# First stage of a hybrid decoder layer: sixteen adaLN panels divided between TensorE and VectorE in pairs

### What is the reference?

```python
mod = jax.nn.silu(c) @ w_ada[l] + b_ada[l]                      # c (1, 2048), w_ada (2048, 12288)
sh1, sc1, gt1, sh2, sc2, gt2 = [m[:, None, :] for m in jnp.split(mod, 6, axis=-1)]
h = _layernorm(x) * (1.0 + sc1) + sh1                           # x (1, 512, 2048), f32
z = h @ w_in[l]
q, k, v, u = jnp.split(z, [1024, 2048, 3072], axis=-1)
...                                                             # attention on q, k, v
y = _s5(u.reshape(B, S, 64, 16), lam_re[l], lam_im[l], log_dt[l], ssm_b_re[l], ssm_b_im[l],
        ssm_c_re[l], ssm_c_im[l], ssm_d[l])                     # diagonal states, 64 groups
...                                                             # GLU, norms, w_out, adaLN gate, layer norm
ffn = _peer(h2, w_qp[l], sub_keys[l], expert_u[l], expert_v[l]) # retrieval of experts: most of the time
```

### What does the change do?

The sixteen panels are taken as eight pairs, shift panel p and scale panel 8 + p. The eight scale panels and shift panel 7 go through the ring to TensorE, with one column of silu(c) as the weight and the panel's 256 columns streaming past, 16 matmuls into one PSUM row, which ScalarE copies and TensorE turns into columns. Shift panels 0 to 6 go to VectorE through two slots of their own in `region_b`, sums to a tile of its own. Each pair is finished as it comes, and ScalarE modulates its two tiles of `hT` in place (`Identity` with scale and bias). The statistics of x come after VectorE's first panel, the normalised x overwrites x, the four transposes per tile come after TensorE's third panel. `ssm_b` and `ssm_c` are laid out on the host, so that each matrix is one transfer with long rows, and the transposes of C fall away. The table of masks (1 MB) is loaded behind the ninth ring panel rather than first.

```diff
--- before.py
+++ after.py
...
-        xhat = region_b[:, :].rearrange("p (t d) -> p t d", t=TT)
...
-        order = [("ada", n) for n in range(len(ADA1))]
+        order = [("ada", n) for n in tuple(range(8, 16)) + (7,)]
...
-        by_pe = (2, 5, 8, 11, 13, 15)
+        SUMMED = 16
...
-            if n in by_pe:
-                for c2 in range(2):
-                    for k in range(KD):
-                        mm = pe.matmul(ps[:, 7, 2 * n + c2:2 * n + c2 + 1], w[:, k, c2 * P:(c2 + 1) * P], csig[:, k:k + 1],
-                                       start=False, stop=(k == KD - 1), skip_group_check=True)
-            else:
-                pe.wait_ge(ada_sum, len([m for m in range(n + 1) if m not in by_pe]))
-                for c2 in range(2):
-                    mm = pe.matmul(ps[:, 7, 2 * n + c2:2 * n + c2 + 1], w[:, 0, c2 * P:(c2 + 1) * P], ones[:, 0:1],
-                                   start=(n == 0 and c2 == 0), stop=True, skip_group_check=True)
+            pe.wait_ge(ada_sum, n - SUMMED + 1)
+            for c2 in range(2):
+                mm = pe.matmul(ps[:, 7, 2 * n + c2:2 * n + c2 + 1], w[:, 0, c2 * P:(c2 + 1) * P], ones[:, 0:1],
+                               start=(n == SUMMED and c2 == 0), stop=True, skip_group_check=True)
...
-            Bn = one.enter_context(nc.sbuf_tensor("Bn", [P, 2, ST, GP], F32))
-            Bt = region_a[:, 0:2048].rearrange("p (n f) -> p n f", n=4)
-            Bd = region_a[:, 2048:4096].rearrange("p (n i e) -> p n i e", n=2, e=2 * GP)
-            Cd = region_a[:, 4096:6144].rearrange("p (n q e) -> p n q e", n=2, e=P)
+            Bn = one.enter_context(nc.sbuf_tensor("Bn", [P, 2, ST * GP], F32))
+            sums = one.enter_context(nc.sbuf_tensor("ada_first_sums", [P, 2, PC], F32))
+            flat = one.enter_context(nc.sbuf_tensor("ada_rows", [1, 2, PC], F32))
+            Bt = region_c[:, 4096:6144].rearrange("p (n f) -> p n f", n=4)
+            Bd = region_c[:, 6144:8192].rearrange("p (n i e) -> p n i e", n=2, e=2 * GP)
+            PAIRS1 = KD // 2
+            BY_DVE = PAIRS1 - 1
...
-                    sp.dma_start(kc[:, :], consts).then_inc(const_in, 16)
...
+                    def load_first(lo, hi):
+                        for p in range(lo, hi):
+                            if p >= 2:
+                                sp.wait_ge(first_sum, p - 1)
+                            sp.dma_start(aside[p % 2], ADA1[p][0]).then_inc(first_in[p % 2], 16)
+
                     load_panels(sp, 0, 1)
+                    load_first(0, 1)
                     for t in range(TT):
                         sp.dma_start(resid[:, t, :], x_v[:, t, :]).then_inc(x_in, 16)
+                    load_panels(sp, 1, 2)
+                    load_first(1, 2)
                     for n, b in enumerate((ssm_b_re, ssm_b_im)):
-                        sp.dma_start(Bn[:, n], b.rearrange("l (i g) n q -> (g n) (l i) q", g=2)).then_inc(b_in, 16)
-                    load_panels(sp, 1, 6)
-                    sp.wait_ge(cz, 1)
+                        sp.dma_start(Bn[:, n], b).then_inc(b_in, 16)
+                    load_panels(sp, 2, 3)
+                    load_first(2, 3)
+                    load_panels(sp, 3, 4)
+                    load_first(3, 4)
+                    load_panels(sp, 4, 5)
                     for n, cc in enumerate((ssm_c_re, ssm_c_im)):
-                        for r in range(8):
-                            sp.dma_start(Cd[GP * r:GP * (r + 1), n, :, NS * (r % 2):NS * (r % 2) + NS],
-                                         cc.rearrange("l (q r) e n -> r e (l q) n", r=8)[r]).then_inc(c_in, 16)
-                    load_panels(sp, 6, first["u"] + RING)
+                        sp.dma_start(CT[n], cc.rearrange("p (q s) -> p q s", q=SC)).then_inc(c_in, 16)
+                    load_first(4, 5)
+                    load_panels(sp, 5, 6)
+                    load_first(5, 6)
+                    load_panels(sp, 6, 7)
+                    load_first(6, 7)
+                    load_panels(sp, 7, 9)
+                    sp.dma_start(kc[:, K_MASK:K_SWAP], consts[:, K_MASK:K_SWAP]).then_inc(mask_in, 16)
+                    load_panels(sp, 9, first["u"] + RING)
...
+                    def copy_row(g):
+                        act.wait_ge(row_ps, g + 1)
+                        if g >= 2:
+                            act.wait_ge(pair_ps, g - 1)
+                        act.copy(flat[0:1, g % 2, :], ps[0:1, g % 2, 0:PC]).then_inc(row_ok, 1)
+
+                    def modulate(p):
+                        act.wait_ge(pair_ok, p + 1)
+                        for k in (2 * p, 2 * p + 1):
+                            act.activation(hT[:, k, :], hT[:, k, :], ACT.Identity,
+                                           bias=modT[:, k:k + 1], scale=modT[:, 16 + k:17 + k])
+
+                    copy_row(0)
+                    act.wait_ge(var_ok, 1)
+                    act.activation(rstd, rstd, ACT.Sqrt).then_inc(sq_ok, 1)
+                    copy_row(1)
                     act.wait_ge(s5_ask, 1)
                     act.activation(s5c[:, 0, :], lam[:, 64:96], ACT.Exp).then_inc(s5_act, 1)
                     act.wait_ge(s5_ask, 2)
                     act.activation(s5c[:, 3, :], s5c[:, 1, :], ACT.Exp).then_inc(s5_act, 1)
+                    copy_row(2)
+                    for k in range(KD):
+                        act.wait_ge(tr_ok, k + 1)
+                        act.copy(hT[:, k, :], ps[:, 2 + k % 4, :]).then_inc(ev_ok, 1)
+                    act.wait_ge(ev_ok, KD)
                     act.wait_ge(s5_ask, 3)
                     act.activation(s5c[:, 5, :], s5c[:, 4, :], ACT.Sin).then_inc(s5_act, 1)
                     act.activation(s5c[:, 6, :], s5c[:, 4, :], ACT.Sin, scale=0.5).then_inc(s5_act, 1)
-                    act.wait_ge(var_ok, 1)
-                    act.activation(rstd, rstd, ACT.Sqrt).then_inc(sq_ok, 1)
+                    copy_row(3)
+                    modulate(0)
+                    copy_row(4)
+                    modulate(1)
+                    act.wait_ge(c_in, 32)
+                    act.activation(CT[1], CT[1], ACT.Copy, scale=-1.0)
+                    copy_row(5)
+                    modulate(2)
+                    copy_row(6)
+                    modulate(3)
+                    copy_row(7)
+                    modulate(4)
                     for n in range(16):
                         act.wait_ge(bt_ps, n + 1)
-                        act.copy(BT[n // 8][:, n % 8, :], ps[:, n % 2, 0:P]).then_inc(bt_ev, 1)
-                    for n in range(16):
-                        act.wait_ge(ct_ps, n + 1)
-                        q = n % 8
-                        act.activation(CT[n // 8][:, q, :], ps[:, n % 2, 0:P], ACT.Copy,
-                                       scale=1.0 - 2.0 * (n // 8)).then_inc(bt_ev, 1)
-                    for k in range(KD):
-                        act.wait_ge(tr_ok, k + 1)
-                        act.copy(hT[:, k, :], ps[:, 2 + k % 4, :]).then_inc(ev_ok, 1)
+                        act.copy(BT[n // 8][:, n % 8, :], ps[:, 2 + n % 4, 0:P]).then_inc(bt_ev, 1)
+                    copy_row(8)
+                    for p in range(5, PAIRS1):
+                        modulate(p)
...
+                    def first_sums(p):
+
+                        w = aside[p % 2]
+                        dve.wait_ge(first_in[p % 2], 16 * (p // 2 + 1))
+                        if p:
+                            dve.wait_ge(first_sum, p)
+                        for k in range(KD):
+                            if k < 2:
+                                ins = dve.tensor_scalar(ada_acc[:, k, :], w[:, k, :], csig[:, k:k + 1], None, ALU.mult)
+                            else:
+                                dve.wait_ge(v.s, v.n - 1)
+                                ins = dve.scalar_tensor_tensor(ada_acc[:, k % 2, :], w[:, k, :], csig[:, k:k + 1],
+                                                               ada_acc[:, k % 2, :], ALU.mult, ALU.add)
+                            ins.then_inc(v.s, 1)
+                            v.n += 1
+                        dve.wait_ge(v.s, v.n)
+                        if p >= 2:
+                            dve.wait_ge(pair_ps, p - 1)
+                        dve.tensor_tensor(sums[:, p % 2, :], ada_acc[:, 0, :], ada_acc[:, 1, :], ALU.add).then_inc(first_sum, 1)
+
+                    def shift_scale(p):
+
+                        dve.wait_ge(pair_ps, p + 1)
+                        both = modT[:, 0:32].rearrange("p (a k) -> p a k", a=2)[:, :, 2 * p:2 * p + 2]
+                        dve.tensor_tensor(both, both, ps[:, 6 + p % 2, 0:4].rearrange("p (a k) -> p a k", a=2), ALU.add)\
+                           .then_inc(pair_ok, 1)
...
+                    first_sums(0)
+
+                    dve.wait_ge(x_in, 16 * TT)
+                    for t in range(TT):
+                        for n in range(4):
+                            ins = dve.bn_stats(stats[:, n, :], resid[:, t, 512 * n:512 * (n + 1)])
```

(189 more changed lines are left out.)

8 lines of the change are left out of this document (1 added, 7 removed).

### What does the profiler show before the change?

How to read it: one execution, slowest core, us unless ns; L and a number is a source line. 1 busy time by engine, 2 the same in 40 slices (tenths; PEclk the granted TensorE clock), 3 DMA queues, 4 the chain that set the end, 5 groups by cost and what they waited for, 6 DMA issues and landing times.

```text
span 3598.0 us, 30233 instructions
## 1 busy us (share of the span) xinstructions
PE 3188.7 (89%) x11391; PEld 2067.4 (57%) x11391; DVE 2417.0 (67%) x3690; ACT 373.9 (10%) x825; POOL 1328.7 (37%) x1003
## 2 busy tenths in 40 slices
PE   3898999879987898699999999999899998999990
PEld 3743333356646886457888888888544333434440
DVE  6436999766654488878999964444555656565668
ACT  0112333122230100200000000000000000000000
POOL 0004666510000022332167788886232333332322
PEclk9899999989998999799999999999999999999995
DMA  8522001286465867799999999999999999999995
GB/s 308 215 112 100 32 39 47 94 302 235 164 247 233 330 258 286 295 423 421 391 354 373 362 378 376 379 372 380 419 416 419 418 418 412 419 419 417 419 421 219
DMA packets 190048, 1108.41 MB, mean 308 GB/s; under 512 B 62880, under 2 KB 63440, under 8 KB 71760
## 3 DMA queue, kind: packets, MB, share of 16 engines
q0 software_dynamic: 119872, 574.80, 41.5%
q1 hardware_dynamic: 70032, 531.68, 37.5%
HBM read 1068.48 MB, written 37.93 MB: 308 GB/s over the span
## 4 chain that ended last, share of the span: by engine, by line
DMA 30%; DVE 18%; POOL 10%; PE 8%; issue 4%; ACT 0%; SPq 0%; DVEq 0%; POOLq 0%
DMA region_b<-in_expert_v,picks 24%; POOL gmat L1499 7%; PE ps L1326 6%; DMA region_b<-in_expert_u,picks 5%; DVE region_b L1685 4%; DVE area L1702 3%; POOL region_b L1492 2%; PE ps L1358 2%; DVE small L1562 1%; DVE kc L1685 1%; DMA wring<-in_w_out 1%; DVE area L1685 1%; DMA resid<-in_expert_v,picks 1%; DVE wring L1685 0%; DVE cand L1639 0%
## 5 line engine op out<-in xcount | busy, mean ns | idle before, releaser
L1380 PE MATMUL ps<-area,wring 128*128 128x256 f32 x4096 | 884.3, 379 | 0.6 <-ACT resid L1431 0.6
L1380 PEld LDWEIGHTS ps<-area,wring 128*128 128x128 f32 x4096 | 778.2, 190 | 106.5 <-ACT resid L1431 0.8
L1702 DVE SCALAR_TENSOR_TENSOR area<-region_b,small,area 128x2048 f32<-128x2048 f32 x168 | 394.8, 2351 | 288.6 <-DMA region_b<-in_expert_v,picks 286.3
L1392 PE MATMUL ps<-wring 128*128 128x512 f32 x1024 | 451.3, 603 | 40.2 <-DVE wring L1733 31.6
L1392 PE MATMUL ps<-wring,area 128*128 128x512 f32 x1024 | 448.1, 600 | 23.4 <-DVE area L1733 23.4
L1492 POOL DMA_INDIRECT region_b<-in_expert_u,picks x165 | 185.4, 1124 | 681.1 <-DVE picks L1646 383.2
L1499 POOL DMA_INDIRECT gmat<-small,picks x256 | 405.0, 1582 | 78.0 <-issue 78.0
L1685 DVE CUSTOM_DVE_ANT_0 region_b<-region_b,ps 128x2048 f32<-128x2048 f32 x133 | 303.0, 2286 | 143.7 <-DMA region_b<-in_expert_u,picks 143.2
L1492 POOL DMA_INDIRECT region_b<-in_expert_v,picks x170 | 219.3, 1290 | 474.9 <-DVE area L1702 461.5
L1392 PEld LDWEIGHTS ps<-wring 128*128 128x128 f32 x1024 | 197.8, 194 | 293.3 <-issue 247.8
L1392 PEld LDWEIGHTS ps<-wring,area 128*128 128x128 f32 x1024 | 196.9, 193 | 274.5 <-issue 246.9
(11 more groups left out here) (303 smaller groups left out, 3543.4 us busy)
## 6 DMA issues: line engine op xcount, KB each, us to landing
wring<-in_expert_ut SPq DMA_DIRECT2D x128, 1024.0 KB, 8.5
wring<-in_expert_v SPq DMA_DIRECT2D x128, 1024.0 KB, 9.2
region_b<-in_w_ada SPq DMA_DIRECT2D x28, 2048.0 KB, 8.0
wring<-in_w_ada SPq DMA_DIRECT2D x20, 2048.0 KB, 8.8
wring<-in_w_in SPq DMA_DIRECT2D x16, 2048.0 KB, 8.0
wring<-in_w_out SPq DMA_DIRECT2D x16, 2048.0 KB, 11.7
wring<-in_w_qp SPq DMA_DIRECT2D x16, 2048.0 KB, 11.8
gmat<-zero POOLq DMA_DIRECT2D x16, 1024.0 KB, 18.0
```

What stands on the lines that cost most here:

```text
L1380: mm = pe.matmul(ps[:, 4 + a % 4, 0:DT], w[:, k, :], h2T_rest[:, k, P:3 * P], start=(k == 0), stop=(k == KD - 1))
L1392: mm = pe.matmul(ps[:, n, :], piece[q % KEEP][:, j, P * (n // 4):P * (n // 4 + 1)], stream[i % NSTREAM][:, 512 * (n % 4):512 * (n % 4 + 1) ...
L1702: ins = dve.scalar_tensor_tensor(a, gather_buf[b], coef[:, s:s + 1], a, ALU.mult, ALU.add)
```

### How long did it take before?

| | |
|---|---|
| median time, 3 runs | 3608.78 us |
| the profiled execution: its time | 3599.83 us |
| the same execution: span of the profile | 3598.0 us |
| busy over the span: PE, DVE, ACT, POOL | 89%, 67%, 10%, 37% |
| mean granted TensorE clock | 0.948 |
| transfers in the first 200 us, mean and fullest slice | 236 GB/s, 436 GB/s |
| an adaLN panel of the first 200 us, issue to landing, median | 9.4 us |
| VectorE waiting for an adaLN panel in the first 200 us | 46.0 us, 5 times, longest 15.8 us |
| SyncE's queue waiting for TensorE to use a panel, same stretch | 127.9 us (83.5 + 44.4) |

### Faster or slower?

Run time went down by 1.5%.

The changed kernel takes 3550.22 us (median of 4 runs, 3547.73 to 3558.36) against 3610.02 us before (4 runs, 3605.19 to 3613.81): ratio 0.9845, 95% interval 0.9834 to 0.9857, 59.8 us less. The forecast was 3548 us, in a range of 3533 to 3568.

What follows compares the result with a forecast made beforehand. A ring of three panels waiting in order for slow consumers bounded the first stage; afterwards VectorE and transfers would. Stage end near 113 instead of 178 us saves 65, less 4 for the clock: 3548 us, range 3533 to 3568.

Steps and rivals of the forecast that it cites:

- 32 weight loads a panel in the old form: First stage, before the change: each of TensorE's six panels was said to take 32 weight loads.
- VectorE's list: First stage: seven panels, statistics, normalising, state-space arithmetic and B, 76 us; starts near 17, ends near 98 us.
- Transfers and VectorE as equal limits: First stage: 41 MB of transfers at about 430 GB/s need 95 us, agreeing with VectorE's end near 98 us.
- 3.5 us for a row panel: TensorE, first stage: 16 matmuls of 256 columns at 0.216 us each, 3.5 us a panel, so no limit.
- Behind VectorE's last sum: First stage's end: modulating and B copies 6 us, row eight 3.5, turn 1.2, six modulations 3; ends near 113.
- The reserve of 4 us for a slower clock: A 30 us half-clock stretch falling into dense matmuls would cost some 15 us; 4 us of this was taken.
- That the gain reaches the end nearly whole: Next stage onward: instructions, transfers and engine loads stay, so the first stage's 65 us should arrive nearly whole.
- The rival of late slots for VectorE: First stage: slots refill 14 us late at seven panels, 98 us more, 3641 us; slower by over 0.2%: chance 0.03.

### Why was the prediction right, and where it was off?

It forecast 3548 us; measured are 3550.2. Most steps held. One term was half its size, one wait was missing, and the clock was counted on the wrong side; that the total came so near is in part luck.

**The main cause.** The first stage ends at 120.4 us instead of 178.2, because two engines are now fed at once and TensorE takes its panels in a form that costs it 7.1 us a panel instead of 13.8, because its clock then stays at full speed. With the state matrices packed in the old kernel, the stage ended at 166.6 us, 11.6 us earlier. On top of that, TensorE's row form (the vector as the weight, the panel streaming past) alone brought 10.0 us (156.6), the two feeds with the old form alone 8.5 us (158.1), and both together 46.2 us (120.4): 27.7 us exist only when both are there. In the old ring a faster TensorE waits for VectorE's panels; with the new feeds, an old-form TensorE has nine panels in a row, eight of them at 13.8 us. "The feeds" here are the pairs, VectorE's own two slots, the order of the work, the modulation on ScalarE and the late table of masks together; they were not separated further, and the packing of C was not undone in the changed kernel.

**Why a row panel is cheaper.** The prediction named 32 weight loads a panel in the old form against 16 matmuls in the new one. The traces show another reason. At the same clock the two forms cost the same: at full clock the old form's 64 instructions a panel stand 0.110 us apart, which makes 7.0 us (an estimate from 44 of them in one panel of the kernel before), and the row form's 32 stand 0.216 us apart, 7.07 us. But under the old form the granted clock was 0.50 while TensorE was busy for 76 of 78 us (in the changed kernel with the old form), and a panel took 13.8 us, whereas in the changed kernel the clock was 1.00 from 50 to 120 us. That the form is what sets the clock is read from these traces; no run changed the clock alone.

**VectorE's list** was forecast to start near 17 us, to hold 76 us of work and to end near 98. It started at 18.4 us, was busy for 73 us, waited 3.3 us for x and ended at 98.9 us. This was the longest term and it held.

**Transfers and VectorE as equal limits** held: from 20 to 100 us the changed stage moved 424 to 427 GB/s with the transfer engines full. The Trainium skill, page DMA: Bandwidth & Descriptors, section Where 436 GB/s comes from, derives a ceiling of 435 GB/s at the memory's ports, and by that ceiling the trace agrees: 427 are 98% of it. The same section says that for loads from HBM the HBM side binds at about 358 GB/s, a figure that it gets by dividing a stack's 716 GB/s between two cores; here one core ran alone and its loads held 427, and the measurement decides.

**The step that failed: 3.5 us for a row panel.** The prediction took 884.3 us for 4096 matmuls of 256 columns, 0.216 us each, and multiplied by the program's 16. But a count in a group is of instructions, and each f32 matmul of the program is two of them: a row panel shows 32 instructions and 7.07 us. Seven of the nine panels hide it under VectorE and the transfers. The last two don't. With half the matmuls of every row left out, which is the assumed price, the stage ended at 115.3 us and the kernel took 3544.2 us. The profile of the kernel before could have told it: the old form, 32 loads of weights by the program, stood there as 64 in 13.8 us.

**The wait that was missing: the last but one row panel.** Behind VectorE's last sum the prediction put 6 us for a modulation and the copies of B, 3.5 for the last row panel, 1.2 for its turn and 3 for six modulations; these add up to 13.7 us, so to an end near 112, not the 113 that it gave. It took for granted that the row panel before the last was done by then. Its transfer landed only at 97.2 us and it ended at 104.3, 5.4 us behind VectorE's last sum; at 3.5 us a panel it would still have ended 1.8 us behind it. The rest took 4.1, 7.1 and 4.9 us: 98.9 and 21.5 make the 120.4 measured.

**The reserve of 4 us for a slower clock** had the wrong sign. The prediction feared that a stretch at 0.50 would fall into dense matmuls, and held that such a stretch had cost little at the end of the old stage. It had cost there: TensorE's last panel of the old stage ran at 0.50 and took 13.79 us, against the 7.0 estimated for full clock. The change took such stretches away. What is left of them are short ones at the start of the row panels (the second row panel took 9.5 us, with a granted clock of 0.50 from 33 to 38 us); they lie under VectorE's work. The mean granted clock that the profiles print for the whole kernel, 0.948 in both, doesn't show this, as the profile of before prints 1.00 for panels of the old stage that ran at half clock (see the last section). That the reserve wasn't used up hid part of the miss: 65 us less 4 were forecast, 59.8 are measured.

**That the gain reaches the end nearly whole** held. Median time less the start of the second stage lies between 3425 and 3432 us in seven kernels whose first stages differ by 63 us. The rival of late slots for VectorE, 14 us at each panel, is out: it waited 9.1 us for its panels in all, 7.0 of that before the first.

### What carries over to other kernels?

When two engines share a ring of buffers in one fixed order, making one engine faster gives little (TensorE's panels took 27.4 us less here and 10 arrived), and giving each its own supply gives little while one of them is slow (8.5 us); try the two together before dropping either. Compare two forms of a product at the same granted clock before crediting one with the time: here the difference in price between them was the clock. Before multiplying a mean from a profile, divide the group's count by the calls of the program: an f32 matmul stood as two instructions. And look behind the last item of the longest list: here 21.5 of 120.4 us of the stage are a series of small steps after it.

### What did the runs show of the hardware?

The two forms get a different clock. In the changed kernel with the old form, TensorE was busy with 128 x 1 matmuls and their weight loads almost without a gap, and the granted clock stayed at 0.50 (1.2 GHz), as a window of that kernel shows:

```profile
80.00:158.00 78.00, 75.95 (x357) 75.41 (x357) 23.38 (x60) 12.36 (x28) 0.00 (x0) 0.50 0.49 182
```

A panel took 13.79 us there, its instructions 0.213 us apart. In three kernels one panel of the old form came directly behind the 64 transposes of x, began at full clock and took only 9.24 to 9.31 us. In the kernel before, the panel and its two parts read:

```profile
146.17 9.31 PE L213 MATMUL ps<-small,wring 128*128 128x1 f32 x64
```

```profile
146.17:151.00 4.83, 4.83 (x46) 4.83 (x44) 4.83 (x13) 1.41 (x3) 0.00 (x0) 0.99 0.41 176
151.00:155.35 4.35, 4.35 (x23) 4.35 (x22) 0.99 (x3) 0.00 (x0) 0.00 (x0) 0.50 0.02 4
```

Up to 151.0 us 44 of its 64 instructions start, 0.110 us apart; the other 20 stand 0.213 us apart (the counts in the windows include what only reaches into them). TensorE was busy all the time, and the clock still fell, 4.8 us into the panel. The form of 256 streamed columns has 0.216 us from one instruction to the next at 1.00, 7.07 us a panel, and 0.427 us at 0.50: the first two row panels, which began after TensorE had been idle for 4 and 11 us, took 9.1 and 9.5 us, the second as follows:

```profile
33.30:38.30 5.00, 5.00 (x12) 1.49 (x13) 4.86 (x10) 0.00 (x0) 0.00 (x0) 0.50 0.96 399
38.30:42.82 4.52, 4.51 (x21) 1.60 (x19) 4.23 (x12) 0.20 (x1) 0.00 (x0) 1.00 1.06 444
```

So both forms double their price at half clock, and at the same clock they cost the same (64 x 0.110 = 7.0 us, an estimate, against 7.07; 13.8 us against 32 x 0.427 = 13.7, also an estimate). Only under the row form did the clock stay up.

The printed clock can't be trusted early in a span. At 42.6 us of the kernel before it is 1.00, but the panel there took 13.79 us with its instructions 0.213 us apart, as at 0.50; in the changed kernel it is 1.00 from 13 to 18 us, although the weight loads stood 0.43 us apart. The first change that the trace of the kernel before records is at about 151 us; before it, the spacing of the matmuls tells the clock and the printed figure doesn't.

The Trainium skill, page TensorE: Matmul & The Clock Gate, section What's actually happening, says that the throttled state is the default and activity releases it. The second row panel agrees, by the two windows above. The 78 us of the old form don't: PE was busy for 76 of them and the clock stayed at half.

An issue of many small pieces can hold the issuing queue for long: the second B matrix held it for 16.2 us in the kernel before. It held it for 29.1 us in the changed kernel with B loaded as before, where the pieces are the same, three more panels of 2 MB stood ahead of it, and the 1.5 MB table of constants was no longer loaded whole. What was queued ahead was not varied by itself, so that it sets the length of the issue is not shown.
